# Recurrence, output projection and network of a first layer in one part, tables asked for by hand, constant products in pauses

## What was changed

The part with the head norm is gone, and recurrence, head norm, output projection and network stand in one part. In the last recurrence steps ScalarE writes the high parts of the first two weight groups of the output projection and VectorE the low part of the first; VectorE folds `gn_b`, `gn_w`, the bonus and the gate together in earlier ones. The first three output tiles take the attention's four rows first, and the recurrence's four rows later. The recurrence's state, W and U lie in another area. ScalarE's function tables are asked for by hand, with one set for Ln and Exp. TensorE multiplies an identity by constants at four places of the second layer. Apart from the places shown, the preloads stand ahead of the early norms, the attention's norms, the key norm, the network, the second layer's stages and the experts.

```diff
-        def split_low(dve, g):
-            for n in range(GROUP):
+        def split_low(dve, g, pieces=range(GROUP)):
...
+        def keep_running(pe, n, bank):
+
+            for _ in range(n):
+                nc.tensor.matmul(ps[bank][:, 0:S], ident, const[:, 0:S], start=True, stop=True)
...
                 def key_norm():
+                    act.preload_act_table_set(LOG)
                     act.wait_ge(kk_floor_ready, 1)
                     act_then(act, nc.scalar.activation(flat(kk_scale), flat(kk_scale), ACT.Ln, scale=KK_SCALE))
+                    act.preload_act_table_set(LOG_EXP)
                     nc.scalar.activation(flat(kk_scale), flat(kk_scale), ACT.Exp, scale=-0.5, bias=par("kk_bias")).then_inc(kk_scale_ready, 1)
 
...
-        state = [tile8(TEMP_ + 14336), tile8(TEMP_ + 14848)]
-        W, U = tile8(TEMP_ + 15360), tile8(TEMP_ + 15872)
+        state = [slot_area(2, at, 8, C) for at in (0, 512)]
+        W, U = slot_area(2, 1024, 8, C), slot_area(2, 1536, 8, C)
...
+                sp.wait_ge(y_taken, NCH)
+                load_ahead(sp, G_IN0 + N_IN0 - 1, G_FFN + FT)
+                sp.dma_start(gate_up, io["gate_up"]).then_inc(gates_loaded, 16)
+                load_ahead(sp, G_FFN + FT, G_OUT1)
...
-        with nc.Block(no_gpsimd_drain=True) as block:
-            @block.tensor
-            def _(pe):
-                for n in range(2):
-                    nc.tensor.matmul(ps[n][:, :], cst("headsum"), halves(yA, n), start=True, stop=True).then_inc(mean_ready, 1)
-                for n in range(2):
-                    pe.wait_ge(centred, n + 1)
-                    nc.tensor.matmul(ps[2 + n][:, :], cst("headsum"), halves(y_sq, n), start=True, stop=True).then_inc(var_ready, 1)
-
-            @block.scalar
-            def _(act):
-
-                split_high(act, G_OUT0)
-                x_high(act, yT, (2, 3))
-                for n in range(2):
-                    act.wait_ge(var_ready, n + 1)
-                    act_then(act, nc.scalar.activation(halves(y_rstd, n), two(2 + n), ACT.Ln, scale=1.0 / HD, bias=par("gn_eps")))
-                for n in range(2):
-                    nc.scalar.activation(halves(y_rstd, n), halves(y_rstd, n), ACT.Exp, scale=-0.5).then_inc(y_rstd_ready, 1)
-                x_high(act, yT, (0, 1), lambda j: act.wait_ge(gated, j + 1))
-
-            @block.vector
-            def _(dve):
-                for n in range(2):
-                    dve.wait_ge(mean_ready, n + 1)
-                    dve_then(dve, nc.vector.scalar_tensor_tensor(halves(yA, n), two(n), -1.0 / HD, halves(yA, n), mul, add))
-                    nc.vector.tensor_tensor(halves(y_sq, n), halves(yA, n), halves(yA, n), mul).then_inc(centred, 1)
-                split_low(dve, G_OUT0)
-                x_low(dve, 1, yT, (2, 3))
-                for n in range(2):
-                    dve.wait_ge(y_rstd_ready, n + 1)
-                    y = halves(yA, n)
-                    dve_then(dve, nc.vector.tensor_tensor(y, y, halves(y_rstd, n), mul))
-                    for i in (2 * n, 2 * n + 1):
-                        dve_then(dve, nc.vector.tensor_scalar(yA[:, i], yA[:, i], par("gn_w", i), par("gn_b", i), mul, add))
-                    dve_then(dve, nc.vector.tensor_tensor(y, y, halves(bonus, n), add))
-                    nc.vector.tensor_tensor(y, y, halves(gate, n), mul).then_inc(gated, 1)
-                for n in range(2):
-                    x_low(dve, 1, yT, (n,), 2 + n)
...
-                project_out(pe, G_OUT0, T_OUT0, 1)
+                for n in range(2):
+                    if n == 0:
+                        pe.wait_ge(y_taken, NCH)
+                    nc.tensor.matmul(ps[4 + n][:, :], cst("headsum"), halves(yA, n), start=True, stop=True).then_inc(mean_ready, 1)
+
+                def out0_rows(j, rows, first, last):
+
+                    g, n = G_OUT0 + j // GROUP, j % GROUP
+                    w = tile_parts(g, n)
+                    for k in rows:
+                        done = split_product(ps[j // 2][:, (j % 2) * S:(j % 2 + 1) * S], (w[0][:, k], w[1][:, k]), x_parts(k),
+                                             first and k == rows[0], last and k == rows[-1], skip_group_check=True)
+                    if last:
+                        done.then_inc(tile_done, 1)
+
+                nc.tensor.matmul(ps[0][:, :], v_tok[:, 0], const[:, 0:2 * S], start=True, stop=True)
+                ATT_ROWS, RW_ROWS, EARLY = range(RT, KT), range(RT), GROUP
+                for j in range(EARLY):
+                    if j != 1:
+                        tile_ready(pe, G_OUT0, j)
+                    for rows in (range(4, 6), range(6, 8)) if j == 0 else (ATT_ROWS,):
+                        if j == 0:
+                            pe.wait_ge(x_split_ready, 4 + rows[0] // 2 - 1)
+                        out0_rows(j, rows, rows[0] == 4 and j == 2, False)
+                    if j < 2:
+                        pe.wait_ge(centred, j + 1)
+                        nc.tensor.matmul(ps[6 + j][:, :], cst("headsum"), halves(y_sq, j), start=True, stop=True).then_inc(var_ready, 1)
+                for j in range(EARLY):
+                    for rows in (range(0, 2), range(2, 4)) if j == 0 else (RW_ROWS,):
+                        if j == 0:
+                            pe.wait_ge(x_split_ready, 4 + rows[0] // 2 + 3)
+                        out0_rows(j, rows, False, rows[-1] == 3)
+                for j in range(EARLY, KT):
+                    if j % GROUP != 1:
+                        tile_ready(pe, G_OUT0 + j // GROUP, j % GROUP)
+                    out0_rows(j, range(KT), True, True)
...
-                split_high(act, G_OUT0 + 1)
...
+                        nc.scalar.activation(U, bank8(3), ACT.Copy).then_inc(u_copied, 1)
+                        if r >= 2:
+                            split_high(act, G_OUT0 + r - 2)
+
+                act.wait_ge(y_ready, NCH)
+                x_high(act, yT, (2, 3))
+                for n in range(2):
+                    act.wait_ge(var_ready, n + 1)
+                    act_then(act, nc.scalar.activation(halves(y_rstd, n), two(6 + n), ACT.Ln, scale=1.0 / HD, bias=par("gn_eps")))
+                for n in range(2):
+                    nc.scalar.activation(halves(y_rstd, n), halves(y_rstd, n), ACT.Exp, scale=-0.5).then_inc(y_rstd_ready, 1)
+                x_high(act, yT, (0, 1), lambda j: act.wait_ge(gated, j + 1))
...
+                        y_out(r)
+                        if r == 0:
+                            for i in range(RT):
+                                last = nc.vector.scalar_tensor_tensor(bonus[:, i], bonus[:, i], par("gn_b", i), gate[:, i], add, mul)
+                            dve_then(dve, last)
+                        if r == 1:
+                            nc.vector.memset(v_tok[:, :, :], 0.0)
+                            for i in range(RT):
+                                last = nc.vector.tensor_scalar(gate[:, i], gate[:, i], par("gn_w", i), None, mul)
+                            dve_then(dve, last)
+                        if r == 2:
+                            split_low(dve, G_OUT0)
+
+                x_low(dve, 1, yT, (2,))
+                for n in range(2):
+                    dve.wait_ge(mean_ready, n + 1)
+                    dve_then(dve, nc.vector.scalar_tensor_tensor(halves(yA, n), two(4 + n), -1.0 / HD, halves(yA, n), mul, add))
+                    nc.vector.tensor_tensor(halves(y_sq, n), halves(yA, n), halves(yA, n), mul).then_inc(centred, 1)
+                    if n == 0:
+                        x_low(dve, 1, yT, (3,), 1)
+                for n in range(2):
+                    last = nc.vector.tensor_tensor(halves(yA, n), halves(yA, n), halves(gate, n), mul)
+                dve_then(dve, last)
+                split_low(dve, G_OUT0 + 1, (0,))
+                for n in range(2):
+                    dve.wait_ge(y_rstd_ready, n + 1)
+                    y = halves(yA, n)
+                    dve_then(dve, nc.vector.tensor_tensor(y, y, halves(y_rstd, n), mul))
+                    nc.vector.tensor_tensor(y, y, halves(bonus, n), add).then_inc(gated, 1)
+                for n in range(2):
+                    x_low(dve, 1, yT, (n,), 2 + n)
+                split_low(dve, G_OUT0 + 1, (1, 2))
...
+                keep_running(pe, 5, 4)
                 for t in range(TT):
                     for j in range(GH):
                         pe.wait_ge(o_scaled, GH * t + j + 1)
@@ -1627,6 +1665,7 @@
                             last = nc.tensor.transpose(ps[4 + j][:, v * S + t * P:v * S + (t + 1) * P], o_tok[:, t, j, v * P:(v + 1) * P], ident)
                         if t:
                             last.then_inc(o_turned, 1)
...
+                keep_running(pe, 16, 0)
...
+                keep_running(pe, 6, 7)
...
                 nc.tensor.matmul(ps[5][:, 2 * E:3 * E], cst("ones"), chosen[:, 1], start=False, stop=True).then_inc(ranks1_ready, 1)
+                keep_running(pe, 16, 7)
```

(187 more changed lines are left out.)

39 lines of the change are left out of this document (6 added, 33 removed).

## What the kernel has to compute

```python
def rwkv7_mixer(p, ...):
    ...
    y = y_f + y_b                               # both directions of the recurrence
    mean = jnp.mean(y, axis=-1, keepdims=True)  # of each head
    var = jnp.mean(jnp.square(y - mean), axis=-1, keepdims=True)
    y = ((y - mean) * lax.rsqrt(var + RWKV_GN_EPS)).reshape(Bn, S, RW_DIM)
    y = y * gn_w.astype(jnp.float32) + gn_b.astype(jnp.float32)
    bonus = jnp.sum(rh * k_fwd * per_head(r_k), axis=-1, keepdims=True) * vh
    y = (y + bonus.reshape(Bn, S, RW_DIM)) * g.astype(jnp.float32)
    ...

def even_layer(x, ...):
    p = rms_norm(x, norm1) @ w_in
    y_a = rwkv7_mixer(p[..., :RW_IN], ...)
    y_b = gqa_axial_attention(p[..., RW_IN:], q_norm, k_norm)
    x = x + jnp.concatenate([y_a, y_b], axis=-1) @ w_out
    return x + swiglu(rms_norm(x, norm2), ffn_gate, ffn_up, ffn_down)

def odd_layer(x, ...):
    p = rms_norm(x, norm1) @ w_in
    x = x + gla_mixer(p, ...) @ w_out
    return x + moe_swiglu(rms_norm(x, norm2), router, exp_gate, exp_up, exp_down)
```

## Baseline

| | |
|---|---|
| median of 3 executions | 1686.65 us (1686.63 to 1687.36) |
| profiled execution | 1685.95 us, span 1684.2 us |
| granted clock, mean | 0.977 |
| TensorE matmul busy | 1575.2 us (94%) |
| VectorE busy | 1277.2 us (76%) |
| ScalarE busy | 1078.4 us (64%) |
| chain that ended last | PE 58%, DVE 2%, issue 1%, ACT 1% |

### Its profile

The page is one execution under the profiler, slowest core; times in us unless marked ns, Lnnn a source line. Parts: engine busy times, 40 slices in busy tenths (PEclk is TensorE's granted clock), DMA queues, the critical chain, the costliest instruction groups (busy, mean ns, idle before and its releaser), DMA issues.

```text
span 1684.2 us, 35533 instructions
## 1 busy us (share of the span) xinstructions
PE 1575.2 (94%) x13674; PEld 1429.3 (85%) x13674; DVE 1277.2 (76%) x1746; ACT 1078.4 (64%) x1668; POOL 0.2 (0%) x4
## 2 busy tenths in 40 slices
PE   6987886999999868999999999999999999999996
PEld 6766786999989857898898898998898898998995
DVE  6855326655555865589899899889889889889885
ACT  5653335544445434677777777777777777777774
POOL 0000000000000000000000000000000000000000
PEclk9988998999999988999999999999999999999998
DMA  8002003455544312599999999999999999999992
GB/s 333 8 1 114 4 4 150 154 184 187 187 152 150 113 39 102 195 369 364 345 371 370 345 367 369 339 372 357 349 371 358 348 367 359 351 369 360 355 366 108
DMA packets 71967, 425.49 MB, mean 253 GB/s; under 512 B 8128, under 2 KB 8128, under 8 KB 37712
## 3 DMA queue, kind: packets, MB, share of 16 engines
q1 hardware_dynamic: 71888, 424.38, 67.7%
HBM read 423.30 MB, written 1.05 MB: 252 GB/s over the span
## 4 chain that ended last, share of the span: by engine, by line
PE 58%; DVE 2%; issue 1%; ACT 1%; DVEq 0%; ACTq 0%
PE bank L156 18%; PE bank L158 18%; PE bank L157 18%; PE bank L1804 1%; PE bank L1821 1%; ACT w_high L150 1%; PE bank L1770 1%; DVE w_low L153 1%; DVE more_slots_low L153 0%; PE bank L2060 0%; DVE slots_low L153 0%; DVE scratch L1989 0%; PE bank L1779 0%; DVE scratch L2128 0%; DVE x_tok_low L153 0%
## 5 line engine op out<-in xcount | busy, mean ns | idle before, releaser
L153 DVE TENSOR_TENSOR w_low<-ring,w_high 128x1024 fp32r<-128x1024 f32 x801 | 951.7, 1220 | 133.2 <-ACT w_high L150 133.1
L150 ACT ACTIVATE w_high<-ring 128x1024 fp32r<-128x1024 f32 x801 | 811.1, 1052 | 51.0 <-PE bank L158 41.0
L156 PE MATMUL bank<-w_high,slots_high 128*96 128x256 f32 x896 | 257.3, 287 | 0.3 <-issue 0.3
L156 PE MATMUL bank<-w_high,more_slots_high 128*96 128x256 f32 x896 | 257.2, 287 | 0.0
L158 PE MATMUL bank<-w_high,slots_low 128*96 128x256 f32 x896 | 250.3, 279 | 0.0
L158 PE MATMUL bank<-w_high,more_slots_low 128*96 128x256 f32 x896 | 250.3, 279 | 0.0
L157 PE MATMUL bank<-w_low,more_slots_high 128*96 128x256 f32 x896 | 250.2, 279 | 0.0
L157 PE MATMUL bank<-w_low,slots_high 128*96 128x256 f32 x896 | 250.2, 279 | 0.0
L150 ACT ACTIVATE turned_high<-bank 128x96 fp32r<-128x96 f32 x224 | 56.5, 252 | 234.5 <-PE bank L1804 234.5
L156 PE MATMUL bank<-w_high,turned_high 128*96 128x512 f32 x448 | 176.6, 394 | 0.7 <-DVE turned_low L153 0.7
L158 PE MATMUL bank<-w_high,turned_low 128*96 128x512 f32 x448 | 176.6, 394 | 0.0
(11 more groups left out here) (354 smaller groups left out, 2563.3 us busy)
## 6 DMA issues: line engine op xcount, KB each, us to landing
ring<-in_w_moe SPq DMA_DIRECT2D x224, 1024.0 KB, 7.1
ring<-in_w_moe SPq DMA_DIRECT2D x224, 512.0 KB, 7.2
ring<-in_w_ffn SPq DMA_DIRECT2D x22, 1536.0 KB, 6.6
ring<-in_w_in SPq DMA_DIRECT2D x15, 1536.0 KB, 6.8
ring<-in_w_out SPq DMA_DIRECT2D x6, 1536.0 KB, 7.1
scratch<-in_x SPq DMA_DIRECT2D x2, 512.0 KB, 3.7
out_y<-xn SPq DMA_DIRECT2D x2, 512.0 KB, 3.8
const<-in_const SPq DMA_DIRECT2D x1, 948.0 KB, 12.8
```

The costliest lines, as they stand in the source:

```text
L150: return nc.scalar.activation(dst, src, ACT.Copy)
L153: return nc.vector.tensor_tensor(dst, src, high.bitcast(f32), sub)
L156: nc.tensor.matmul(out, left[0], right[0], start=start, stop=False, **flags)
```

## Expected

The prediction took pauses in which TensorE waits as the bound: 12 (boundary) - 2 (recurrence) + 5 (tables elsewhere) + 4 (constant products) = 19 us, so 1686.65 - 19 = 1668 us, range 1658 to 1678.

## Timing with the edit

The kernel now needs 1.2% less time.

The changed kernel took 1666.68 us (median of 4, 1665.28 to 1668.72), the kernel before 1687.01 us beside it: a ratio of 0.9883, with a 95% interval of 0.987 to 0.9897. Measured once more, beside its parts, it took 1667.76 us against 1686.28 us, 0.99 (0.9885 to 0.9916). The time moved by 17 to 20 us, and the forecast was 1668.

What follows compares the result with a forecast made beforehand.

Steps and rivals of the forecast that it cites:

- The three kinds of place: Pauses in which TensorE waits: recurrence to first output projection, table loads outside it, pauses given constant products; 12, 5, 4 us.
- The boundary: Between the recurrence's last addition and the last projection pair added, 42.9 us long: a gain of about 12 us.
- about 11 us of dependent steps: At the first layer's boundary, ahead of 156 matmuls: mean, centring, variance, Ln, Exp and gating, about 11 us.
- 156 matmuls in 18 us: First output projection: of 192 matmuls, 36 run early on attention rows; the other 156 take 18 us.
- The two table loads in the gating: Old boundary stretch: two table loads, 1.3 us each, listed within the about 21 us beyond the matmuls.
- A loss of 2 us in the recurrence: Splits and folding among ScalarE's and VectorE's recurrence steps: about 2 us lost.
- Tables elsewhere: Table loads on the path outside the boundary: about 5 us, at second layer's projection, router and early.
- The two loads at the router: Two table loads ahead of the router, counted on the path at 1.3 us a load.
- Constant products: Second layer's pauses: holding the clock brings back about 5 us, less 1 where products outlast the pause: 4.
- half a microsecond for a 512-column product: Constant products' size: a 512-column one about 0.5 us, so sixteen of 256 columns take 4 to 8 us.
- took off 1 in all: Constant products: 1 us subtracted from their about 5 us gain where they outlast the pause.

## Afterwards

### Why the prediction was right

The forecast was 1668 us (1658 to 1678), and the kernel took 1666.68 us, 0.9883 of the time before, and 0.99 when measured again. The three kinds of place were the right ones. The total came so close because errors cancelled, which is luck: the boundary gave less than forecast and the constant products too, table loads elsewhere gave more, and a loss put on the recurrence didn't come.

**The main cause** is that TensorE's pauses became shorter, in two ways. Merging the recurrence, head norm and output projection into one part gave 5.4 us alone (ratio 0.9968), and asking for the function tables ahead gave 4.6 us alone (0.9973). Both together, without the constant products, gave 13.6 and 14.8 us in two measurements (0.9919 and 0.9912): 3.6 and 4.8 more than their sum, with intervals of about 2 us on each of these numbers. The constant products add about 2 us (0.9900 against 0.9912 side by side, with intervals that overlap). By places, of 20.8 us between the two profiles 9.2 were won at the boundary, about 8 by table loads elsewhere and about 2 by constants; 2.0 in the recurrence are within its spread, and 0.8 were lost behind the experts' last split.

**The boundary: 12 us forecast, 9.2 measured.** From the recurrence's last addition to the last projection pair the stretch shrank from 42.88 to 33.64 us. The forecast put about 11 us of dependent steps ahead of 156 matmuls in 18 us. The steps took 13.1 us, and the rest 20.5. Of the first excess 1.7 us came from the early attention rows themselves: they stand ahead of the variance matmuls, and with them held back the gating began 7.98 us after the recurrence and not 9.70. The second excess has the clock in it: it fell behind the wait of 3.46 us, and from 262 to 268 us, at 0.72, only 39 matmuls ran and not 52, which is 1.5 us. The same instructions in another profile, of the kernel without constant products, kept the full clock and took 32.18 us for the whole stretch, and in a further one of that kernel 34.81. So up to 2.6 us of this stretch are the clock's.

Of the 9.2 us, 4.6 are the products' earlier start (13.10 us after the recurrence and not 17.73) and 4.6 lie behind it, where 36 products fewer are left. With the early rows held back the whole stretch was 37.08 us, 3.4 more. How much splits, folding and one part boundary instead of two gave, each by itself, wasn't measured.

**The two table loads in the gating** were listed among the costs of the old stretch. That step was wrong: with the table requests alone the old order took 42.76 us there, against 42.88. ScalarE's two loads lay beside 4.8 us of VectorE's splits. In the merged part one of the two is on the path: the load for Ln lies in ScalarE's wait for the variance, the load for Exp stands between Ln and Exp. With automatic loads the first product on the gated rows came 14.37 us after the recurrence and with requests 13.10: 1.3 us, one load. The merged stretch took 35.96 us with automatic loads and 33.64 without; the other 1.0 us lie behind that product and go with a longer stretch of low clock.

**A loss of 2 us in the recurrence** isn't seen. Its stage took 115.12 us before and 113.09 after. The weights' high parts went into ScalarE's pauses (a wait for TensorE fell from 7.00 to 4.17 us beside 2.94 us of splitting), and the last two additions of its output stood 7.58 us apart in both. In seven profiles of kernels with these splits the stage took 111.7 to 114.8 us, and in the one with table requests alone, without them, 113.34. Neither the loss nor the gain of 2 us is clear of this spread.

**Tables elsewhere: 5 us forecast, about 8 seen in the places.** 2.6 us up to the recurrence, 1.4 in the network, 2.6 ahead of the second output projection, 1.3 at the first Silu of the experts. The 1.4 of the network stand in profiles alike in their clock: 310.20 and 308.83 us without a fall of it, 311.70 (merged part alone) and 310.30 (the same with requests) with one. The two loads at the router, which were counted, gave nothing: ScalarE had done its norm's steps and waited for VectorE 1.92 us before and 4.49 after, and its next step began 9.89 us after its copies in both. The Trainium skill's page "ScalarE: Activation LUTs", section "What ACT_TABLE_LOAD costs", has 1283 ns for a load and about 1380 ns more for a drain. The 1283 ns are this trace's too. The drain isn't seen here: two loads gone ahead of the second projection shortened ScalarE's steps from 6.42 to 3.85 us, 2.57 us, which is two times 1.283, and the measurement decides.

**Constant products: 4 us forecast, about 2 measured.** They ended in time for the second output projection and held the clock there: 40.73 us with them, 42.24 without. At the router they outlasted the pause. The forecast took half a microsecond for a 512-column product, but the four records it read belong to two products, as the trace has two records for each; so sixteen of 256 columns took 6.8 us at the full clock, where its figure gives 4. The gather, the product that picks the experts' rows, began 16.39 us after ScalarE's copies with the constants and 13.08 without, 3.3 us later where the forecast took off 1 in all, and the gain that was left is 0.25 us. Nor do they always hold the clock. Behind them TensorE waited 2.27 us in the changed kernel, and the clock stayed at 1.00; with the early rows held back it waited 2.28 us, and from 610 to 614 us the clock was 0.76; that stage took 42.23 us, as if they weren't there. With automatic tables TensorE waited 1.82 us, and the clock fell there too.

**What stays open.** Of the 3.6 to 4.8 us by which tables and merging together exceed their sum, 1.3 are the load for Exp. Much of the rest may be falls of the clock that don't belong to the change: in the network's stage both kernels with one half alone had one, worth 1.5 us, and of the two profiles with both halves and no constants one had it and one not. The kernel with the tables alone also had the fall in the experts that cost 2.2 us, and so had both profiles without constants. What decides whether the clock falls at such a place wasn't found, and whether the constants keep it away in the experts wasn't tried.

### What to carry to other kernels

A load or a wait of one engine costs nothing while another engine's longer work stands beside it, and can cost in full once that work is moved away (one of two loads did here, 1.3 us). Two changes at one boundary can then give more together than alone, so look again at what the first one uncovers. Work moved ahead into a pause should not stand in front of the instruction that ends the pause: here 36 early matmuls took 4.2 us off the path, and put 1.7 us back by delaying a variance.

A filler for the clock is worth at most what the work behind it loses at the low clock (1.5 us here for a projection's first products). It must end before that work can start, so measure what one filler takes: sixteen took 6.8 us, and at the router they delayed the gather by 3.3 us. In two of four profiles the clock fell behind the filler all the same.

### What the runs showed of the hardware

- One and the same program ran with and without a fall of the clock at the same place. Without the constant products the first layer's boundary took 34.81 us in one profile, with a clock of 0.58 from 262 to 268 us, and 32.18 in another, at 1.00; the network's stage took 308.83 us in the first and 310.30 in the second. The Trainium skill's page "TensorE: Matmul & The Clock Gate", Part 1, section "What's actually happening", says that the window in which activity is looked at runs freely, so that the same kernel varies with its phase. The trace agrees in that equal work gets different clocks; the phase itself no run here shows.
- What a fall costs hangs on where it lies. Early in the experts the clock fell in six of nine profiles. In two of them it was full again when TensorE's wait there was over, and the experts took 982.4 and 982.6 us, no more than without a fall (982.3 to 982.5); in four it stayed low behind the wait, and they took 984.5 to 984.7.
- Such a fall (2.2 us) costs as much as most single steps of this change. A difference of 2 us between two profiles has to be placed in its stage before it is put down to the change.
- Requested tables are loaded at once: the first load moved from 10.48 us to 0.74 us, where ScalarE waits for the first weights.
